# Sample indexer of a decoder step: head sums in column groups, a ring of six key chunks, page numbers in registers

**Profile.** One profiled execution on the slowest core, in us unless ns is written; L12 is line 12 of the kernel. 1 busy time (PEld: TensorE's weight loads), 2 busy tenths in 40 slices (PEclk: granted clock), 3 DMA queues, 4 the chain that ended last, 5 costly groups with the idle time before them and its releaser, 6 DMA issues.

```text
span 3010.4 us, 58315 instructions
## 1 busy us (share of the span) xinstructions
PE 2920.4 (97%) x23619; PEld 2766.7 (92%) x23619; DVE 1772.1 (59%) x2331; ACT 950.3 (32%) x1349; POOL 363.9 (12%) x149
## 2 busy tenths in 40 slices
PE   6999899999999998999899999999999999999998
PEld 5999369999977776999899999999999999999998
DVE  5555349789654444115877777777777743333344
ACT  4222212211144444223433333433433322212133
POOL 4333323333300001332000000000000000000000
PEclk8999999999999999999899999999999999999999
DMA  6322233333389999631333323323233343334332
GB/s 216 84 70 70 77 82 98 103 96 91 101 313 404 403 404 353 194 104 52 120 101 104 115 99 117 101 99 119 99 110 109 98 141 101 115 97 120 116 119 92
DMA packets 400474, 421.93 MB, mean 140 GB/s; under 512 B 12232, under 2 KB 351545, under 8 KB 398321
## 3 DMA queue, kind: packets, MB, share of 16 engines
q1 hardware_dynamic: 385829, 407.89, 41.4%
q10 hardware_dynamic: 12436, 7.62, 0.8%
q0 software_dynamic: 2048, 4.20, 0.5%
HBM read 384.83 MB, written 35.06 MB: 139 GB/s over the span
## 4 chain that ended last, share of the span: by engine, by line
PE 80%; DMA 3%; DVE 2%; SPq 0%; issue 0%; ACT 0%; DVEq 0%; ACTq 0%
PE PS L1275 32%; PE PS L836 20%; PE PS L1305 19%; DMA kpage<-in_cache_k 3%; PE PS L1098 3%; PE PS L1125 2%; PE PS L1159 1%; PE PS L1119 1%; PE PS L1183 0%; PE PS L1086 0%; PE PS L1139 0%; DVE MC L2257 0%; PE PS L1065 0%; PE PS L1000 0%; DVE X L2252 0%
## 5 line engine op out<-in xcount | busy, mean ns | idle before, releaser
L1275 PE MATMUL PS<-MC,hl 128*128 128x288 f32 x7392 | 987.9, 296 | 6.7 <-DVE hl L2163 4.3
L1275 PEld LDWEIGHTS PS<-MC,hl 128*128 128x128 f32 x7392 | 986.2, 189 | 8.0 <-DVE hl L2163 4.5
L1305 PE MATMUL PS<-GHL,w2hl 128*128 128x288 f32 x4224 | 564.1, 296 | 4.6 <-DVE GHL L2357 4.6
L1305 PEld LDWEIGHTS PS<-GHL,w2hl 128*128 128x128 f32 x4224 | 563.3, 189 | 5.3 <-DVE GHL L2357 5.3
L836 PE MATMUL PS<-HH,wh 128*128 128x288 f32 (+1 forms) x2112 | 463.0, 301 | 14.7 <-DVE HL L1847 4.5
L836 PE MATMUL PS<-HH,wl 128*128 128x288 f32 (+1 forms) x2112 | 454.5, 297 | 0.0
L836 PE MATMUL PS<-HL,wh 128*128 128x288 f32 (+1 forms) x2112 | 454.0, 297 | 0.0
L1618 ACT ACTIVATE hl<-fraw 128x1024 fp32r<-128x1024 f32 x264 | 280.0, 1061 | 465.1 <-PE PS L1275 349.5
L761 POOL TENSOR_TENSOR wl<-raw,wh 128x2048 fp32r<-128x2048 f32 x66 | 303.8, 4603 | 612.7 <-ACT wh L1342 599.6
L2163 DVE TENSOR_TENSOR hl<-fraw,hl 128x1024 fp32r<-128x1024 f32 x264 | 327.0, 1239 | 77.2 <-ACT hl L1618 71.5
L836 PEld LDWEIGHTS PS<-HH,wh 128*128 128x128 f32 (+1 forms) x2112 | 340.3, 188 | 25.3 <-issue 9.7
(11 more groups left out here) (207 smaller groups left out, 2379.5 us busy)
## 6 DMA issues: line engine op xcount, KB each, us to landing
kpage<-in_cache_k SPq DMA_DIRECT2D x128, 512.0 KB, 7.5
vpage<-in_cache_v SPq DMA_DIRECT2D x128, 512.0 KB, 7.3
raw<-in_w_in SPq DMA_DIRECT2D x50, 1024.0 KB, 5.7
fraw<-in_w_gate SPq DMA_DIRECT2D x22, 2048.0 KB, 8.0
fraw<-in_w_up SPq DMA_DIRECT2D x22, 2048.0 KB, 8.1
w2raw<-in_w_down SPq DMA_DIRECT2D x64, 704.0 KB, 4.8
raw<-in_w_out SPq DMA_DIRECT2D x16, 1024.0 KB, 6.0
h_keep<-sg SPq DMA_DIRECT2D x22, 576.0 KB, 2.8
```

The lines of the kernel that those rows point to most:

```text
L1275: last = nc.tensor.matmul(out, weights[:, w, k * P:(k + 1) * P], MC[i][:, h, k, :], start=(i in (0, 1, 3, 4) and k == 0 and w + h == 0), s ...
L1305: last = nc.tensor.matmul(pair(t)[:, n, :], w2hl[t % 2][:, w, f * P:(f + 1) * P], GHL[q % 2][:, h, f, n * HALF:(n + 1) * HALF], start=(f = ...
```

**Starting point.**

- median of 3 runs: 3015.59 us (3011.55 to 3016.05)
- the profiled execution: 3012.18 us, span 3010.4 us
- granted TensorE clock: 0.988 of full speed
- TensorE busy: 2920.4 us, 97%
- VectorE busy: 1772.1 us, 59%
- ScalarE busy: 950.3 us, 32%
- GpSimd busy: 363.9 us, 12%
- sample indexer, 312.9 to 410.8 us: 97.9 us of the span

**Task.**

```python
def index_scores(qi, ki, wi):
    s = jnp.einsum('bqhe,bse->bqhs', qi, ki, preferred_element_type=jnp.float32) * (IDX_DIM ** -0.5)
    return jnp.einsum('bqhs,bqh->bqs', jax.nn.relu(s), wi.astype(jnp.float32))
...
    ik_past = cache_idx_k[layer, page_table].reshape(B, past, IDX_DIM)
    ik_all = jnp.concatenate([ik_past, ki], axis=1)
    sc = index_scores(qi, ik_all, wi)
    _, idx = lax.top_k(sc, topk)
```

**Modification.** The key chunks go through a ring of six buffers, even chunks loaded by SyncE and odd ones by GpSimd. Page numbers of the first 24 chunks are read into registers between the sixteen projection tiles before (whose loops are unrolled for it). The low part of the weight tile S_K+1 is made after all chunk loads. The four large head sums of a batch row are issued together, one row later, each with a 32-column weight tile into its own group of 32 PSUM partitions, and the new keys' scores go to a buffer of their own. The scores of the new keys read `kiT` directly. The sums are copied out by eight copies of 32 rows, and the projection S_K is issued ahead of the wait for them.

```diff
 CHUNK = 2 * PAGE
 KRING, VRING = 5, 6
+IRING, IKRING = 4, 6
+AHEAD = 12
 NCH = PAST // CHUNK
 N_CHUNK = DB * NCH
 N_SCORE = NCH + 1
...
             return slice(first + b * DT, first + (b + 1) * DT) if isinstance(b, int) else bass.ds(b * DT + first, DT)
+        def index_pages(eng, k):
+
+            return [eng.value_load(pages[0:1, n:n + 1], min_val=0, max_val=n_phys - 1) for n in range(4 * k, 4 * k + 4)]
+
+        def by_gpsimd(k):
+
+            return k % 2 == 1
+
         def value_slot(p):
             return (p - DB * NPG) % VRING
...
         XT = at("XT", OFF_C, [P, KT, NT])
         qkT = at("qkT", OFF_C, [P, 2 * NH, NT])
         in_c = Place(OFF_C)
-        ikraw = in_c("ikraw", [P, 4, 4 * HD])
-        ikT = in_c("ikT", [P, 2, NKEY])
-        irelu = in_c("irelu", [P, 3, 512])
+        ikraw = in_c("ikraw", [P, IKRING, 4 * HD])
+        ikT = in_c("ikT", [P, 2, PAST])
+        irelu = in_c("irelu", [P, IRING, 512])
+        assert in_c.offset <= OFF_M
         in_c = Place(OFF_C)
         DH = in_c("DH", [P, NPOOL, NT], F32R)
         DL = in_c("DL", [P, NPOOL, NT], F32R)
...
         wrow = in_m("wrow", [P, 576])
         pr = in_m("pr", [P, BLK_W])
         qis = in_m("qis", [P, DB, P])
+        inew = in_m("inew", [P, 2, DT])
         in_m = Place(arena)
         staterow = in_m("staterow", [DB * STATE, POOL_W])
         ust = in_m("ust", [NS, 2, P])
...
             sp.wait_ge(x_copied_act, 10)
             sp.wait_ge(x_copied_dve, 10)
             sp.dma_start(x_keep, XT[:, :, :].rearrange("p k n -> p (k n)")).then_inc(x_kept, 16)
-            with sp.Fori(0, IH // 2) as i:
-                for j in range(2):
-                    slot(2 * i + (S_QI + j), j, columns(win_v, i * (2 * P) + (C_QI + j * P)))
+            numbers = {}
+            for s in range(S_QI, S_K):
+                slot(s, s % 2, columns(win_v, in_col(s)))
+                if s == S_QI:
+                    sp.wait_ge(pages_in, 16)
+                if s - S_QI < AHEAD:
+                    numbers[2 * (s - S_QI)] = index_pages(sp, 2 * (s - S_QI))
             sp.wait_ge(x_kept, 16)
-            sp.wait_ge(pages_in, 16)
             for f in (KT - 4, KT - 1):
                 sp.wait_ge(*low_of(0, f))
-            for b in range(DB):
-                if b == 1:
+            for k in range(4 * DB):
+                if k == 4:
                     for s in (S_K, S_K + 1):
                         slot(s, s % 2, columns(win_v, in_col(s)))
-                for c in range(2):
-                    if b:
-                        sp.wait_ge(ik_turned, 4 * (b - 1) + c + 1)
-                    for j in range(4):
-                        pg = sp.value_load(pages[0:1, b * NPG + 4 * c + j:b * NPG + 4 * c + j + 1], min_val=0,
-                                           max_val=n_phys - 1)
-                        sp.dma_start(ikraw[:, c, j * HD:(j + 1) * HD],
-                                     cache_idx_k[0, bass.ds(pg, 1), :, :].rearrange("o p d -> p (o d)")
-                                     ).then_inc(ik_in[c], 16)
+                if by_gpsimd(k):
+                    continue
+                if k not in numbers:
+                    numbers[k] = index_pages(sp, k)
+                if k >= IKRING:
+                    sp.wait_ge(ik_turned, k - IKRING + 1)
+                for j, pg in enumerate(numbers[k]):
+                    sp.dma_start(ikraw[:, k % IKRING, j * HD:(j + 1) * HD],
+                                 cache_idx_k[0, bass.ds(pg, 1), :, :].rearrange("o p d -> p (o d)")
+                                 ).then_inc(ik_in[k % IKRING], 16)
             for first, col in ((S_K + 2, C_K + 2 * P), (S_Q, C_Q)):
                 n = {S_K + 2: S_Q - S_K - 2, S_Q: NH}[first]
                 with sp.Fori(0, n // 2) as i:
...
             low(0, 0)
             norm_lows(0)
             low(1, 1)
-            with pool.Fori(0, IH // 2) as i:
-                for j in range(2):
-                    low(2 * i + (S_QI + j), j)
-
             pool.wait_ge(pages_in, 16)
+            numbers = {}
+            for s in range(S_QI, S_K):
+                low(s, s % 2)
+                if s - S_QI < AHEAD:
+                    numbers[2 * (s - S_QI) + 1] = index_pages(pool, 2 * (s - S_QI) + 1)
             pool.wait_ge(x_kept, 16)
             for f in (KT - 4, KT - 1):
                 pool.wait_ge(*low_of(0, f))
-            for b in range(DB):
-                if b == 1:
+            for k in range(4 * DB):
+                if k == IKRING:
                     low(S_K, 0)
-                    low(S_K + 1, 1)
-                for c in range(2, 4):
-                    if b:
-                        pool.wait_ge(ik_turned, 4 * (b - 1) + c + 1)
-                    for j in range(4):
-                        pg = pool.value_load(pages[0:1, b * NPG + 4 * c + j:b * NPG + 4 * c + j + 1], min_val=0,
-                                             max_val=n_phys - 1)
-                        pool.dma_start(ikraw[:, c, j * HD:(j + 1) * HD],
-                                       cache_idx_k[0, bass.ds(pg, 1), :, :].rearrange("o p d -> p (o d)")
-                                       ).then_inc(ik_in[c], 16)
+                if not by_gpsimd(k):
+                    continue
+                if k not in numbers:
+                    numbers[k] = index_pages(pool, k)
+                if k >= IKRING:
+                    pool.wait_ge(ik_turned, k - IKRING + 1)
+                for j, pg in enumerate(numbers[k]):
+                    pool.dma_start(ikraw[:, k % IKRING, j * HD:(j + 1) * HD],
+                                   cache_idx_k[0, bass.ds(pg, 1), :, :].rearrange("o p d -> p (o d)")
+                                   ).then_inc(ik_in[k % IKRING], 16)
+            low(S_K + 1, 1)
             with pool.Fori(1, (S_POOL - S_K) // 2) as i:
                 for j in range(2):
                     low(2 * i + (S_K + j), j)
...
                 else:
                     pe.wait_ge(is_relu, 5 * b + j - 3)
-            for b in range(DB):
+            def turn_index_keys(b):
+
                 for c in range(4):
                     n = 9 * b + c
                     wait_work(n)
-                    pe.wait_ge(ik_in[c], 64 * (b + 1))
+                    k = 4 * b + c
+                    pe.wait_ge(ik_in[k % IKRING], 64 * (k // IKRING + 1))
                     for j in range(4):
                         last = nc.tensor.transpose(PS[:, work(n), j * P:(j + 1) * P],
-                                                   ikraw[:, c, j * HD:(j + 1) * HD], ident)
+                                                   ikraw[:, k % IKRING, j * HD:(j + 1) * HD], ident)
                     last.then_inc(ik_turned, 1)
-                def add_heads(c):
-                    pe.wait_ge(is_relu, 5 * b + c + 1)
-                    if b == 0 and c == 0:
-                        pe.wait_ge(psum_read, S_K)
-                    o, w = CH[c]
-                    nc.tensor.matmul(PS[0:NS, c, 0:w], wrow[:, b * NS:(b + 1) * NS],
-                                     irelu[:, (5 * b + c) % 3, 0:w], start=(b == 0), stop=(b == DB - 1)
-                                     ).then_inc(is_summed, 1)
+            def score_index(b):
                 for c, (o, w) in enumerate(CH):
                     n = 9 * b + 4 + c
                     wait_work(n)
                     if c < 4:
                         pe.wait_ge(ik_copied, 4 * b + c + 1)
-                    else:
-                        pe.wait_ge(ik_new, b + 1)
                     if b == 0 and c == 0:
                         pe.wait_ge(qis_copied, IH)
-                    nc.tensor.matmul(PS[:, work(n), 0:w], qis[:, b, :], ikT[:, b % 2, o:o + w],
+                    nc.tensor.matmul(PS[:, work(n), 0:w], qis[:, b, :],
+                                     ikT[:, b % 2, o:o + w] if c < 4 else kiT[:, SEQ + b * DT:SEQ + (b + 1) * DT],
                                      start=True, stop=True).then_inc(is_scored, 1)
-                    if c:
-                        add_heads(c - 1)
-                add_heads(4)
-
-
+
+            def add_heads(b):
+
+                pe.wait_ge(is_relu, 5 * b + 5)
+                if b == 0:
+                    pe.wait_ge(psum_read, S_K)
+                first = b * NS + QUAD * (b // 4)
+                for c in range(4):
+                    nc.tensor.matmul(PS[QUAD * c:QUAD * (c + 1), 2 + b // 4, 0:512], wrow[:, first:first + QUAD],
+                                     irelu[:, (4 * b + c) % IRING, :], start=(b % 4 == 0), stop=(b % 4 == 3),
+                                     skip_group_check=True)
+                nc.tensor.matmul(PS[0:NS, 4, 0:DT], wrow[:, b * NS:(b + 1) * NS], inew[:, b % 2, :],
+                                 start=(b == 0), stop=(b == DB - 1), skip_group_check=True).then_inc(is_summed, 1)
+
+            for b in range(DB):
+                turn_index_keys(b)
+                if b:
+                    add_heads(b - 1)
+                score_index(b)
```

(32 more changed lines are left out.)

**Estimate beforehand.** TensorE was taken to bound the sample indexer: 8 x 7.3 = 58 us plus about 10 made 68 against 98 us, a gain of 30, kept at 28; forecast 2987.5 us, range 2979 to 2998.

**After the run.** The edit saved 1.3% of the run time.

The changed kernel takes 2974.56 us (2972.68 to 2974.93, four runs), the kernel before beside it 3014.87 us: a ratio of 0.9867, interval 0.985 to 0.9884, about 40 us less. The profiled execution took 2974.66 us. The forecast was 2987.5 us, with a range down to 2979: the direction held, and the gain was larger than the range allowed.

A forecast was written before the change was run, and what follows sets the result against it.

The forecast's parts named there:

- TensorE bounds the stage: Sample indexer, 97.9 us between two projection stages: TensorE bounds it at 12.2 us per batch row, and all later stages shift.
- Four column groups overlap: Head sums of a batch row: the groups overlap, so the four large sums fall from 4.2 to about 0.9 us.
- Scores take 0.86 us each: Score products of a batch row: back to back about 0.86 us each, 3.8 us per row with the small one.
- A row of 7.3 us: One batch row in the sample indexer: transposes 2.2, head sums 1.3, scores 3.8, together 7.3 us.
- The remainder, forecast at 10 us: Sample indexer beyond its eight rows: about 10 us for slow-clock start, last drain and a late load at the end.
- The sum of 68 us for the stage: Whole sample indexer: 8 x 7.3 = 58 us plus about 10 us, 68 against 98 us.
- the slow-clock start: Start of the sample indexer: running at a slow clock, counted within the about 10 us added to the rows.
- I keep 28, for loads that bind a little: Gain of the sample indexer: 30 us by the sum, lowered to 28 us for page loads that bind a little.
- A late load at the end: End of the sample indexer: a late load, counted with start and last drain in about 10 us.
- The wait of 2.45 us for the score copy: Sample indexer: this wait goes behind a projection; VectorE's longer copies fall into its idle 13 us there.
- weight lows only as a danger: Sixteen projections before the indexer: GpSimd's extra reads delay their weight lows, a weight load collides with last pages; about 3024 us; slower 0.03.

**Why the prediction found the gain but made it too small.**

The main cause of the measured outcome is TensorE's shorter batch row in the sample indexer, 7.06 us in place of 10.36 (a row of the kernel before that waited for no page), because the four large head sums of a row stand side by side in four column groups and its scores back to back. The projection behind the indexer starts 38.9 us earlier (410.75 to 371.89 us), and the kernel takes 2974.56 us in place of 3014.87. With the sums and scores alternating again and all other parts of the change kept, the row was 10.49 us and that projection started 19.4 us later, so the order of the sums holds half of the 38.9 us. The other half was still won without it. Of it, 7.6 us come from the late weight low (GpSimd makes the low part of a weight tile, now behind all page loads), for which the prediction's sum had no term. Another 2.45 us are the wait for the score copy, and 7.9 us of waits for pages stood in the kernel before and none in that run; these last two are read from the traces.

- **TensorE bounds the stage, and what it saves there shifts all that follows: right.** 38.9 us at the end of the stage, about 40 us in the whole.
- **Four column groups overlap, and the large head sums of a row fall to 0.9 us: right, 0.99 measured.** The estimate came from the attention's products of 32 columns, which already ran so before the change. With the four sums in one group, one behind the other, they took about 3.6 us and the row 9.61 us. The Trainium skill (TensorEngine Tiling (Array Packing), Theoretical Speedup) gives up to 4x for 32 columns; this trace has 3.6 / 0.99, about 3.6.
- **Scores take 0.86 us each, as they no longer wait for a ReLU in between: the size is right, the reason is not what the traces show.** Four scores took 3.70 us in the changed kernel. But before the change the ReLU of a chunk ended 1.35 us before its head sum began (343.37 and 344.72 us), and TensorE had no idle time there: what cost was the alternation itself. It also undoes the groups: with the sums alternating with the scores again, but in their groups, the row was 10.49 us and the kernel 2992.88 us, 18.3 us slower than changed. Only sums that stand side by side overlap. The Trainium skill (TensorEngine Tiling (Array Packing), Key Properties) has a change of tiling mode drain the engine; the trace agrees with that, as a sum between scores takes 0.98 us and each score before one 1.05 us, against 0.86 us back to back, though no run separates the drain from other costs of the change.
- **A row of 7.3 us: nearly right, 7.06 measured.** Eight such rows make 56.5 us and not 58. The remainder, forecast at 10 us, was 65.1 - 56.5 = 8.6. The sum of 68 us for the stage thus came out at 65.1. A part of the 10 us, the slow-clock start, was absent: the first sixteen transposes took 2.10 us, and 3.67 us before.
- **"I keep 28, for loads that bind a little": wrong for the rows, and 2 us of the miss.** Reading a page number costs GpSimd about 0.57 us (four in 2.27 us). With the numbers in registers it issues a page each 0.58 us and not each 1.15, all of the gap gone and not a part. TensorE then waited for a page once in the stage, 4.93 us. With no number read ahead the kernel took 2982.29 us, 7.7 us more, and a row with a wait for a page was 9.4 us.
- **"A late load at the end": right.** It is the next weight tile's load that runs into GpSimd's last four pages. With it held back TensorE's waits for pages fell from 4.93 to 0.58 us, the next projection started 5.8 us earlier, and the kernel took 2968.12 us.
- **The wait of 2.45 us for the score copy goes behind a projection: right.** In the changed kernel TensorE waited for that copy nowhere.
- **The failed step: the sum began at the first transpose and gave the late weight low nothing.** The prediction named weight lows only as a danger. Before the change GpSimd made the low of the second next tile from 302.81 to 307.31 us, and VectorE's last add for the last indexer query tile, which begins at 303.09 us, took 4.83 us for 0.76 us of work. In each of the fifteen query tiles before, the same add, stretched to 4.94 us, lies beside a projection of TensorE; here TensorE had only the last prompt scores and waited 5.41 us for it, then ran at the lower clock level (0.50 of full speed from 308 to 313 us). With this low alone moved, in the kernel before, the add took 0.76 us, the first transpose came 6.0 us and, with those transposes at full clock too, the next projection 7.6 us earlier, and the kernel took 3007.1 us against 3016.47. With it alone put back in the changed kernel, the add took 4.83 us again, the first transpose came 5.9 us and the next projection 4.2 us later, and the time rose by 3.7 us. The Trainium skill (SBUF — State Buffer, SBUF: two separate sides) has a VectorE operation with two SBUF inputs and a GpSimd operation that reads SBUF take an exclusive lock of a shared port pair: the first to start holds it for its whole instruction, and the other is blocked. By that rule, the trace agrees: GpSimd started 0.28 us before VectorE, and the add ended 0.61 us after the subtraction, about its own 0.76 us.

So in the start of the next projection: 6.1 us left out, 2.9 us of stage over-counted and 2 us kept back make 11.0 us, and 10.9 us lie between the forecast 28 and the measured 38.9. The 6.1 us alone are more than the 4.4 us by which the measured time lies under the range. The kernel's time fell by 40.3 us; the 1.4 us beyond the 38.9 are within the interval of the ratio.

The parts do not add up, and no run gives each its own share of the 38.9 us: undone one at a time they cost 18.3 us (order of sums), 13.1 us (groups), 7.7 us (page numbers) and 3.7 us (the low) of the whole time, each uncertain by about 2 us, and the first contains most of the second. Not tried apart: the ring of six without the registers, and the score copy behind a projection.

**What to carry to other kernels.**

Narrow products into separate column groups pay only where they stand side by side; gather them, one step late if need be, and take the full-width products back to back. Before a change is summed, look at the stretch just ahead of its stage as well: an add that takes several times its usual length while GpSimd works costs nothing beside a long projection and everything at the end of one. And when an undone part costs less than its rows say, look for a wait further on that it fed.

**What the runs showed of the hardware.**

- A page number read into a register costs GpSimd about 0.57 us (2.27 us for four), as much as the 0.58 us from one page load to the next with the numbers in registers.
- Eight float32 instructions of 512 columns with 32-column weights: 0.99 us in four column groups side by side, about 3.6 us in one. Two of them between scores with 128-column weights, in a group of their own: 0.98 us.
- An add of VectorE (128x576, both inputs in SBUF) took 0.76 us alone and 4.83 to 4.94 us beside a subtraction of GpSimd that had started 0.3 us earlier. The profile shows the whole time as busy.
- A 1 MB weight load of SyncE sent amid GpSimd's four 64 KB page loads kept the last of them until 361.8 us, 5.3 us after GpSimd's last issue ended; with the load held back TensorE's one wait for a page was 0.58 us.
- After TensorE's waits of about 5 us the granted clock was at its lower level for some microseconds: 0.50 from 308 to 313 us of the kernel before, behind 5.41 us, and 0.50 from 361.8 to 366 us of the changed one, behind 4.93 us.
